# Feed-forward up products as 512-column matmuls over hi and lo features side by side, with down products two tiles later

## The diff under test

The normalised features of the feed-forward stage are stored as `u_both`, hi and lo of each block side by side in 512 columns. For each block of weights one matmul multiplies `w_hi` with both (512 columns), and a second one `w_lo` with hi (256 columns, added to the first half). A tile now fills two banks of PSUM: the left halves hold hi\*hi + lo\*hi, the right halves hi\*lo. ScalarE copies the left halves to `up_sum` (128 x 512), VectorE adds the right halves to it, and all three taps read `up_sum` in SBUF. The down product of a tile comes two up products later, and the SiLU, product and split of tile j-1 are now issued among the steps of tile j. The order of the pieces of weights follows.

```diff
     def ffn_pieces(l):
-        order = up_pieces(l, 0)
-        for j in range(1, FT):
-            order += up_pieces(l, j) + down_piece(l, j - 1)
-        return order + down_piece(l, FT - 1)
+        order = []
+        for j in range(FT + 2):
+            order += (up_pieces(l, j) if j < FT else []) + (down_piece(l, j - 2) if j >= 2 else [])
+        return order
...
+    u_both = over_scr("u_both", SCR - 4096, KT, 2, S)
+    u_f = (u_both[:, :, 0, :], u_both[:, :, 1, :])
...
+    up_sum = [view(scr, 4096 + i * 512, 2, S) for i in range(2)]
...
             for i in range(2):
                 for kk in range(KT // 2):
-                    k = part * KT // 2 + kk
-                    last = mm3(psum[:, j % 2, i * S:(i + 1) * S], (hi[:, i, kk, :], lo[:, i, kk, :]),
-                               [u[:, k, :] for u in u_t], (i, k) == (0, 0), k == KT - 1)
+                    k, bank = part * KT // 2 + kk, 2 * (j % 2) + i
+                    mm(psum[:, bank, :], hi[:, i, kk, :], u_both[:, k, :, :].rearrange("p a s -> p (a s)"), k == 0,
+                       False, True)
+                    last = mm(psum[:, bank, 0:S], lo[:, i, kk, :], u_f[0][:, k, :], False, k == KT - 1, True)
...
     def act_up(l, j):
...
+        act.q.activation(up_sum[j % 2], psum[:, bank:bank + 2, 0:S], ACT.Copy).then_inc(act.done, act.mark("up", l, j))
+
+    def dve_up_sum(l, j):
+        bank = 2 * (j % 2)
+        dve.wait_ge(act, "up", l, j)
+        dve.q.tensor_tensor(up_sum[j % 2], psum[:, bank:bank + 2, S:2 * S], up_sum[j % 2], ALU.add).then_inc(
+            dve.done, dve.mark("up_sum", l, j))
+
+    def act_taps(l, j):
+        act.wait_ge(dve, "up_sum", l, j)
...
-            last = act.q.activation(conv[j % 2][:, i, :], psum[:, j % 2, i * S:(i + 1) * S], ACT.Identity,
+            last = act.q.activation(conv[j % 2][:, i, :], up_sum[j % 2][:, i, :], ACT.Identity,
...
     def pe_ffn(l, free):
         pe_norm(f"n{l}2", free)
-        for j in range(FT):
-            pe_up(l, j)
+        for j in range(FT + 2):
+            if j < FT:
+                pe_up(l, j)
+            if j >= 2:
+                pe_down(l, j - 2)
+
+    def act_ffn(l, x):
+        act_norm(f"n{l}2", [(u_f, gain_of(f"n{l}2"))], (x, "x"))
+        for j in range(FT + 1):
+            if j < FT:
+                act_hi()
+                act_hi()
+                act_up(l, j)
+            if 1 <= j < FT:
+                act_silu(l, j - 1)
+            if j < FT:
+                act_taps(l, j)
+            else:
+                act_silu(l, j - 1)
             if j >= 1:
-                pe_down(l, j - 1)
-        pe_down(l, FT - 1)
...
+                act_hid(l, j - 1)
+            if j >= 2:
                 act_hi()
...
     def dve_ffn(l):
-        dve_norm(f"n{l}2", [(u_t, gain_of(f"n{l}2"))])
-        for j in range(FT):
-            dve_up(l, j)
+        dve_norm(f"n{l}2", [(u_f, gain_of(f"n{l}2"))])
+        for j in range(FT + 1):
+            if j < FT:
+                dve_lo()
+                dve_lo()
+                dve_up_sum(l, j)
             if j >= 1:
+                dve_prod(l, j - 1)
+            if j < FT:
+                dve_taps(l, j)
+            if j >= 1:
+                dve_hid(l, j - 1)
+            if j >= 2:
                 dve_lo()
-            dve_gated(l, j)
```

More of the change, by code:

```diff
@@ L1905, in pe_up @@
             if j >= 2:
-                pe.wait_ge(dve, "conv", l, j - 2)
+                pe.wait_ge(dve, "up_sum", l, j - 2)
             else:
-                for step in evicted(f"mix{l}", 0):
-                    pe.wait_ge(*step)
+                for c in range(2):
+                    for step in evicted(f"mix{l}", c):
+                        pe.wait_ge(*step)
             for i in range(2):
                 for kk in range(KT // 2):
-                    k = part * KT // 2 + kk
-                    last = mm3(psum[:, j % 2, i * S:(i + 1) * S], (hi[:, i, kk, :], lo[:, i, kk, :]),
-                               [u[:, k, :] for u in u_t], (i, k) == (0, 0), k == KT - 1)
+                    k, bank = part * KT // 2 + kk, 2 * (j % 2) + i
+                    mm(psum[:, bank, :], hi[:, i, kk, :], u_both[:, k, :, :].rearrange("p a s -> p (a s)"), k == 0,
+                       False, True)
+                    last = mm(psum[:, bank, 0:S], lo[:, i, kk, :], u_f[0][:, k, :], False, k == KT - 1, True)
             last.then_inc(pe.done, pe.mark("used", n))
@@ L1918, in act_up, with dve_taps @@
     def act_up(l, j):
-        act_hi()
-        act_hi()
+        bank = 2 * (j % 2)
         act.wait_ge(pe, "up", l, j)
         if j >= 2:
-            act.wait_ge(dve, "hid", l, j - 2)
+            act.wait_ge(dve, "conv", l, j - 2)
+        act.q.activation(up_sum[j % 2], psum[:, bank:bank + 2, 0:S], ACT.Copy).then_inc(act.done, act.mark("up", l, j))
+    def dve_up_sum(l, j):
+        bank = 2 * (j % 2)
+        dve.wait_ge(act, "up", l, j)
[4 more added lines that the diff above has]
+        if j >= 2:
+            act.wait_ge(dve, "prod", l, j - 2)
         for i in range(2):
-            last = act.q.activation(conv[j % 2][:, i, :], psum[:, j % 2, i * S:(i + 1) * S], ACT.Identity,
+            last = act.q.activation(conv[j % 2][:, i, :], up_sum[j % 2][:, i, :], ACT.Identity,
                                     scale=col(f"tap2_{l}", j + i * FT), bias=col(f"bias_{l}", j + i * FT))
         last.then_inc(act.done, act.mark("tap2", l, j))
-    def dve_up(l, j):
-        dve_lo()
-        dve_lo()
+    def dve_taps(l, j):
         dve.wait_ge(act, "tap2", l, j)
@@ L1937, in dve_up @@
                     dve.wait_ge(dve, "tap1", l, j, i)
-                dve.q.scalar_tensor_tensor(conv[j % 2][:, i, back:], psum[:, j % 2, i * S:(i + 1) * S - back],
+                dve.q.scalar_tensor_tensor(conv[j % 2][:, i, back:], up_sum[j % 2][:, i, 0:S - back],
                                            col(f"tap{tap}_{l}", j + i * FT), conv[j % 2][:, i, back:], ALU.mult,
@@ L1941, in dve_up, with act_silu, dve_prod, act_hid @@
         dve.also("conv", l, j)
-    def act_gated(l, j):
+    def act_silu(l, j):
         act.wait_ge(dve, "conv", l, j)
+        if j >= 2:
+            act.wait_ge(dve, "prod", l, j - 2)
         act.q.activation(silu[j % 2], conv[j % 2][:, 0, :], ACT.Silu).then_inc(act.done, act.mark("silu", l, j))
+    def dve_prod(l, j):
+        dve.wait_ge(act, "silu", l, j)
+        if j >= 2:
+            dve.wait_ge(dve, "hid", l, j - 2)
+        dve.q.tensor_tensor(prod[j % 2], silu[j % 2], conv[j % 2][:, 1, :], ALU.mult).then_inc(
+            dve.done, dve.mark("prod", l, j))
+    def act_hid(l, j):
         act.wait_ge(dve, "prod", l, j)
@@ L1949, in act_gated, with dve_hid @@
         act.q.activation(hid[j % 2][0][:, :], prod[j % 2], ACT.Copy).then_inc(act.done, act.mark("hid", l, j))
[L1951 to L1954, removed]
+    def dve_hid(l, j):
         dve.wait_ge(act, "hid", l, j)
@@ L1970, in pe_ffn @@
         pe_norm(f"n{l}2", free)
-        for j in range(FT):
-            pe_up(l, j)
-            if j >= 1:
-                pe_down(l, j - 1)
-        pe_down(l, FT - 1)
-    def act_ffn(l, x):
-        act_norm(f"n{l}2", [(u_t, gain_of(f"n{l}2"))], (x, "x"))
-        for j in range(FT):
-            act_up(l, j)
-            if j >= 1:
+        for j in range(FT + 2):
+            if j < FT:
+                pe_up(l, j)
+            if j >= 2:
+                pe_down(l, j - 2)
[12 more added lines that the diff above has]
+                act_silu(l, j - 1)
+            if j >= 1:
+                act_hid(l, j - 1)
+            if j >= 2:
                 act_hi()
-            act_gated(l, j)
         act_hi()
@@ L2158, in pe_c @@
         for c in range(4):
-            free = [(dve, "conv", 0, FT - 2), (dve, "conv", 0, FT - 1)] if c < 2 else c_evicted(c - 2)
+            free = [(dve, "up_sum", 0, FT - 2), (dve, "up_sum", 0, FT - 1)] if c < 2 else c_evicted(c - 2)
             pe_chunk("C", c, "features", u_t, "n10", c % 2, free)
```

## The program it belongs to

```python
def conv_ffn(u, w_up, conv_w, conv_b, w_down):      # u: (1, 256, 1024), D_FF = 2816
    hdn = causal_dwconv(u @ w_up, conv_w) + conv_b   # 2 * D_FF features, 3 taps over the tokens
    gate, val = jnp.split(hdn, 2, axis=-1)
    return (jax.nn.silu(gate) * val) @ w_down
```

## Where the time went without the edit

| | before |
|---|---|
| median of three runs | 1239.48 us (1236.50 to 1239.74) |
| profiled execution, its own time | 1237.24 us |
| its span | 1235.6 us |
| TensorE matmul busy | 1061.0 us, 86% |
| VectorE busy | 749.9 us, 61% |
| ScalarE busy | 631.0 us, 51% |
| chain that ended last, TensorE's share | 74% |

### Its profile

The page is one execution under the profiler, slowest core; times in us unless marked ns, Lnnn a source line. Parts: engine busy times, 40 slices in busy tenths (PEclk is TensorE's granted clock), DMA queues, the critical chain, the costliest instruction groups (busy, mean ns, idle before and its releaser), DMA issues.

```text
span 1235.6 us, 16178 instructions
## 1 busy us (share of the span) xinstructions
PE 1061.0 (86%) x6513; PEld 945.1 (76%) x6513; DVE 749.9 (61%) x1085; ACT 631.0 (51%) x941; POOL 55.2 (4%) x40
## 2 busy tenths in 40 slices
PE   4999888998689746897478999996999976999996
PEld 3877667976578735796468999995998866999995
DVE  2766566455552857653556766775667466766775
ACT  4554776445453641334256555557633447555554
POOL 0000000000000001210000000000043200000000
PEclk9999988999996977996688999997999988999999
DMA  7534343542241321221044666662643333666660
GB/s 238 180 115 132 106 133 109 185 133 68 69 137 36 103 66 52 83 90 50 0 154 130 179 187 191 185 188 86 188 137 120 103 114 99 196 188 184 186 193 35
DMA packets 145189, 158.36 MB, mean 128 GB/s; under 512 B 7617, under 2 KB 98362, under 8 KB 144986
## 3 DMA queue, kind: packets, MB, share of 16 engines
q1 hardware_dynamic: 141968, 152.07, 40.2%
q10 hardware_dynamic: 2506, 3.10, 0.7%
q0 software_dynamic: 640, 2.16, 0.5%
HBM read 156.25 MB, written 1.05 MB: 127 GB/s over the span
## 4 chain that ended last, share of the span: by engine, by line
PE 74%; DVE 13%; ACT 10%; issue 1%; ACTq 1%; DMA 0%; DVEq 0%
PE psum L304 72%; PE psum L313 2%; DVE w_lo L290 2%; DVE feat L1529 1%; ACT w_hi L281 1%; DVE scr L1750 1%; ACT normed L392 1%; DVE u_lo L441 1%; ACT u_hi L431 1%; DVE scr L1307 1%; ACT scr L1277 1%; DVE scr L1315 1%; DVE scr L1318 1%; ACT small L375 1%; DVE scr L1938 1%
## 5 line engine op out<-in xcount | busy, mean ns | idle before, releaser
L290 DVE TENSOR_TENSOR w_lo<-raw,w_hi 128x1024 fp32r<-128x1024 f32 x288 | 355.2, 1243 | 205.7 <-ACT w_hi L281 205.3
L281 ACT ACTIVATE w_hi<-raw 128x1024 fp32r<-128x1024 f32 x288 | 303.2, 1056 | 184.3 <-PE psum L304 166.7
L304 PE MATMUL psum<-u_hi,w_hi 128*128 128x256 f32 x1088 | 313.4, 288 | 10.1 <-DVE w_lo L290 8.9
L304 PE MATMUL psum<-u_lo,w_hi 128*128 128x256 f32 x1088 | 311.1, 286 | 0.0
L304 PE MATMUL psum<-u_hi,w_lo 128*128 128x256 f32 x1088 | 310.9, 286 | 0.0
L304 PEld LDWEIGHTS psum<-u_hi,w_hi 128*128 128x128 f32 x1088 | 212.4, 195 | 14.0 <-DVE w_lo L290 9.3
L304 PEld LDWEIGHTS psum<-u_lo,w_hi 128*128 128x128 f32 x1088 | 212.2, 195 | 2.3 <-issue 0.8
L304 PEld LDWEIGHTS psum<-u_hi,w_lo 128*128 128x128 f32 x1088 | 212.1, 195 | 0.0
L304 PE MATMUL psum<-w_hi,u_hi 128*128 128x512 f32 x432 | 178.8, 414 | 16.8 <-DVE w_lo L290 9.5
L304 PE MATMUL psum<-w_lo,u_hi 128*128 128x512 f32 x432 | 172.3, 399 | 0.0
L304 PE MATMUL psum<-w_hi,u_lo 128*128 128x512 f32 x432 | 172.2, 399 | 0.0
(11 more groups left out here) (251 smaller groups left out, 1161.9 us busy)
## 6 DMA issues: line engine op xcount, KB each, us to landing
raw<-in_ffn_w_up SPq DMA_DIRECT2D x176, 256.0 KB, 3.5
raw<-in_ffn_w_down SPq DMA_DIRECT2D x44, 512.0 KB, 3.7
raw<-in_a_w_in SPq DMA_DIRECT2D x32, 512.0 KB, 3.8
raw<-in_c_w_in SPq DMA_DIRECT2D x32, 512.0 KB, 3.8
raw<-in_ab_w_in SPq DMA_DIRECT2D x28, 512.0 KB, 3.7
raw<-in_w_kv SPq DMA_DIRECT2D x16, 512.0 KB, 3.9
raw<-in_b_w_in SPq DMA_DIRECT2D x16, 512.0 KB, 4.5
raw<-in_a_w_out SPq DMA_DIRECT2D x8, 512.0 KB, 3.5
```

Of the source, the lines that this page charges most:

```text
L281: act.q.activation(w_hi[i % SPLIT][:, :], raw[i % RAW][:, :], ACT.Copy).then_inc(act.done, act.mark("hi", i))
L290: dve.q.tensor_tensor(w_lo[i % SPLIT][:, :], raw[i % RAW][:, :], w_hi[i % SPLIT][:, :].bitcast(F32), ALU.subtract).then_inc(dve.done, dve. ...
L304: return pe.q.matmul(o, lhs, rhs, start=start, stop=stop, **kw)
```

## On the chip

Slower: a run takes 0.73% more time than it did.

| | before | after |
|---|---|---|
| median | 1239.45 us (1236.50 to 1239.74) | 1247.79 us (1246.66 to 1248.96) |
| ratio to before | | 1.0073, 95% interval 1.0053 to 1.0093 |
| profiled execution, its own time | 1237.24 us | 1248.96 us |
| its span | 1235.6 us | 1247.4 us |
| TensorE matmul busy | 1061.0 us | 1067.0 us |

The account below looks back on a forecast made before the run. TensorE was taken to bound both feed-forward stages, until a loop through the other engines makes it wait for weights. Steady tiles +6, first tiles +2 and stage ends -5 us sum to about +3 us: 1242 us, range 1231 to 1250.

Parts of the forecast that it names:

- TensorE alone saves 0.17 us a tile, 8 us in all: Feed-forward tiles: dropping 16 matmuls cuts TensorE's tile from 8.50 to 8.33 us, about 8 us over 44 tiles.
- The weights of the second half come 0.33 us late, and a tile takes 8.66 us: Steady tile: new VectorE work of 1.72 us plus handovers exceeds the weight split's 1.58 us slack; TensorE stands 0.33 us.
- The steady loss: Steady feed-forward tiles, 36 or so: 8.66 us instead of 8.50 each, about 6 us more.
- The first tiles lose about 1 us in each stage: Start of each feed-forward stage: the first tiles lose about 1 us, entering the sum as +2 us.
- The ends give back 2 to 3 us in each stage: End of each feed-forward stage: the last down product follows another and waits less, 2 to 3 us back.
- The sum of +3 us: Whole kernel: +6 us steady tiles, +2 us first tiles, -5 us stage ends, giving 1242 us.
- the outcome that I held the likeliest: Whole kernel: time within 0.3% of before, chance 0.39, against faster 0.27 and slower 0.34.

## Review

### Why the prediction was right in direction and too small

**The main cause.** The change puts a copy out of PSUM (0.61 us), an addition (0.70 us) and the hidden split of the tile before (0.34 us) ahead of VectorE's split of the next weights, and TensorE comes to wait for these weights in every tile. A steady tile takes 8.76 to 8.81 us instead of 8.50: +11.0 us over both feed-forward stages, which changed by +10.2 us in the profiles; the medians moved by 8.3 us, 1239.45 to 1247.79 us, and runs of equal granted clock by 9 to 10 us. With the splits of these weights moved ahead of the taps and all else as changed, a tile took 8.39 us, and the kernel 1237.49 us; with only VectorE's weight split and hidden split exchanged, 8.42 to 8.49 us and 1242.05 us. That shows the cause.

**TensorE alone saves 0.17 us a tile, 8 us in all.** The size was off. In the kernel in which TensorE has no pause, the pairs of one matmul of 512 and one of 256 columns gave 8.50 - 8.39 = 0.11 us a tile, 5 us for 44 tiles. Both spacings, 0.120 us for 256 columns and 0.229 us for 512, had been taken from streams of one shape; in the mixed stream without a pause the 16 pairs of a tile took 5.64 us, 0.353 us each, where 0.349 us had been counted. The Trainium skill, on the page "TensorE: Matmul & The Clock Gate", section "Wait — 56ns, not 53.3ns?", has a fixed cost of about 2.5 ns for each matmul at full clock. The measured gain of each matmul left out is 0.11 us / 16 = 7 ns; the measurement decides, and it lies between that figure and the 11 ns that I counted.

**The weights of the second half come 0.33 us late, and a tile takes 8.66 us.** The mechanism was right: the same engine, the same split, the same place in the tile. The pause itself measured 0.30 us. The tile came out 0.10 us longer than forecast because the first matmul behind the pause took 0.34 us instead of 0.23 us, so that a pause of 0.30 us costs 0.41 us, and because the pairs save less. The steady loss was put at 6 us and was 11.0 us.

**The first tiles lose about 1 us in each stage.** They lost less. Up to the first down product the stages took 32.13 and 31.77 us, where they took 26.37 and 26.02 us; that is 5.76 and 5.75 us more, and nearly all of it is the one up product more (5.64 us without a pause) that now stands ahead of the first down product. The first tile behind it took 8.97 us, 0.2 us above the later ones.

**The ends give back 2 to 3 us in each stage.** This step failed. Beginnings and ends together changed by -0.8 us over both stages. The gain had been read from the last 12 matmuls of the first stage, 4.57 us instead of 2.75 us, as if a wait had made them long. Their granted clock was 0.63; in the second stage the same 12 took 2.98 us at 1.00, so that this part was there to be had once at most. And I had looked at the last down product only, which now follows another. But the one ahead of it waits too: its hidden features are split on VectorE behind the taps of the last tile, and these now wait for copy and addition. The wait for a hidden split went from 2.9 us to 2.3 us in the first stage, and from 2.4 us to 2.3 us in the second. With the down products two tiles later but up products, PSUM sums and taps as before, this wait was 0.9 us in both stages, and the kernel took 1231.76 us. Its stages took 6.9 us less: 5.1 us at the ends, of which 1.6 us is granted clock, and 1.8 us at the beginnings. So the later down products alone give back about what I had forecast, and with the pairs the ends lose it again. The granted clock did not decide between the two kernels: each lost about 1.6 us to it at the end of one stage. After, the last 24 down matmuls of the second stage took 7.35 us at 0.77, against 5.72 us at 1.00 in the first.

**The sum of +3 us** was therefore too small by about the missing end gain and the larger steady loss, and the outcome that I held the likeliest, no change beyond 0.3%, did not come; 1247.79 us lies near the upper edge of the range of 1231 to 1250 us.

### What to carry to other kernels

Work that is added off the busiest engine can still close a ring through it: follow one tile from the end of a product through every in-order queue to the next product that needs anything issued behind it, and compare the sum with the time of a tile. When a change has two parts, run each alone: here the later down products gave 7 us, and the wider matmuls with their extra pass cost 16 us on top of it (1231.76 to 1247.79 us). Where an added pass has to stay, move what feeds the busiest engine ahead of it in the other queues, and look again at the end of the stage, where nothing covers the chain.

### What the runs showed of the hardware

A pause of TensorE of 0.30 us at a granted clock of 1.00 cost 0.41 us, since the first matmul of 512 columns behind it took 0.34 us to its successor instead of 0.23 us. Why it took longer no run here isolates. The busy time hides such pauses; the line of the windows view for 700 to 760 us of the kernel after (length, then busy us and instructions of each engine, granted clock, DMA share, GB/s):

```profile
700.00:760.00 60.00, 59.16 (x304) 49.06 (x303) 44.04 (x70) 35.84 (x56) 0.00 (x0) 1.00 0.63 184
```

Matmuls are busy for 59.16 of 60 us, 99%, while 0.41 of each 8.76 us, 5%, is lost. The Trainium skill, on the page "Trainium Kernel Development and Optimization", section "Performance Expectations", calls matmul busy time a bad measure, because matmuls are pipelined. This trace agrees: the weight loads are busy for 49.06 us here and for 51.22 us in the same stretch of the kernel with the weight splits moved ahead of the taps, which has the same matmuls and no pause. That is 4% less, where matmul busy time falls by 1% (60.00 to 59.16 us).

The granted clock behind the wait at the end of a stage differed by kernel and stage. With the later down products alone, behind waits of 0.9 us, the last matmuls ran at 1.00 in both stages. In the kernels before and after and in the one with the weight splits ahead of the taps, behind waits of 2.3 to 2.9 us, they ran at 1.00 in one stage and at 0.63 to 0.77 in the other; in the last of these both waits were 2.9 us. With the weight split exchanged with the hidden split, behind 3.4 us, the clock was 0.77 and 0.66. With the pairs alone, behind 4.4 and 3.8 us, it was 0.50, the lower of its two levels: there 12 matmuls took 5.47 us, against 2.98 us at 1.00.
